# Eleven operations and waits moved by a place or two in a fused three-layer fp32 kernel

## The chip, the cores and the metric

One Trainium2 chip, of which the kernel uses one core. The time is the device time of one execution in microseconds (us), and the figure for the kernel is the median of its runs. One execution was also recorded by the hardware profiler. The engines are TensorE (PE in the profile), VectorE (DVE), ScalarE (ACT), GpSimd (POOL) and SyncE (SP), which here only issues transfers.

## The reference, cut to what matters

Three layers over one sequence of 512 positions and 1024 features, all in fp32:

```
x = first_block(x, c, ...)      # modulated norm; per head: causal conv + gated recurrence, stick-breaking
                                # attention; mix = sigmoid(ga)*y_a + sigmoid(gb)*y_b; x += gt1*(mix @ w_out);
                                # modulated norm; conv'd gated feed-forward; x += gt2*(... @ ffn_down)
x = x + hybrid_attn_pool(x)     # latent attention (8 heads, rotary part of 64) and a multiscale pool,
                                # gated by silu, one output projection
x = x + retention(x)            # bidirectional retention, 4 heads, group norm, silu gate, projection
return rms_norm(x, final_norm_g)
```

For the first block, with `c` the conditioning vector:

```
mod = c @ ada_w + ada_b;  sh1, sc1, gt1, sh2, sc2, gt2 = split(mod, 6)
h = rmsnorm(x, norm1_g) * (1 + sc1) + sh1
a = exp(log_a(r));  u = sqrt(1 - a*a) * (i * conv(xr));  hs[t] = a[t]*hs[t-1] + u[t];  y_a = hs * gelu(yr)
log_1mb = where(mask, log_beta - z, 0);  attn = exp(log_beta + suffix_sum(log_1mb)) under the mask
```

## The kernel before

**Layout.** Features lie on the 128 partitions, positions along the free dimension, so `x` is eight tiles of 128x512. Every fp32 operand of a projection is split into a high part (rounded to the matmul's type) and a low part (the rest), and a product is three matmuls: high x high, high x low, low x high. A *unit* is one 128-column slab of a weight matrix: eight rows `k` of three matmuls (lines 651 to 653), 24 in all, added up in one PSUM bank. `UNITS` lists all units in the order in which TensorE takes them; `PACKS` joins some small ones into one *entry* (one transfer, one split).

**Weights.** SyncE loads an entry into one of three `raw` slots as soon as GpSimd has split the entry three places before it (`w_split`). ScalarE writes the high half into the entry's *home* (line 1100, in `split_ahead`, which takes the entries in order and stops at one whose home is still read by a unit not yet passed), and GpSimd the low half in two instructions of 512 columns (lines 617 and 620). There are three homes, and two *spare* homes in some stretches. From `w_out` to `p_out` the spare homes lie in `qk_hl`, over the memory that before held the ring of `ada` slabs and the values `vtok`; their first users, `w_out` 3 and 4, have no earlier unit in `PRIOR` and wait for `acc_ready` 6 in place of it.

**Banks.** `BANK` gives each unit a PSUM bank, in turn from two banks (`lin`) or, in wide stretches, from five (`lin` and `big`). A unit waits until the earlier user of its bank has been read (`FREED`). For `xr` that is `conv_done`.

**First block.** The loop over heads in each engine's program runs one head ahead with q, k and v, and handles `g = h - 1` for `xr`, `yr`, `ga`, `gb`. On VectorE, head g needs `shifted_logs` (lines 1671 to 1682), `convolve` (1692), `mask_products` (1701), `decay` (1707 to 1709) and `recur` (1715 to 1741): seven operations up to `y_mixed` and then, after `av_done` and `gb_done`, four more that write `y_hi[:, g]` and `y_lo[:, g]` and raise `mixed`. The last head, g = 7, has a sequence of its own behind the loop. On the way VectorE also accumulates `c @ ada_w` in 48 steps (`accumulate`, line 1580); the last, `accumulate(NADA - 1)`, raises `acc_ready` to 6. TensorE starts `w_out` 0 to 2 with rows 0 to 6, puts head 7's products (line 777) behind the first of them, and then adds row 7 of each.

**Norms.** After each residual stage ScalarE squares the eight rows of `x` (line 1156), GpSimd adds squares 1 to 6 to the one of row 0 (`add_square`, line 595), and `norm_sum` on TensorE sums `sq_sum` (line 700) and the eighth square (line 702) over the partitions; ScalarE takes the root as a logarithm and an exponential (lines 1116 and 1119). `add_square(r, m)` stands in GpSimd's program behind the split of the entry that is m + 5 places after the stage's first. In the first block, `norm_apply` on VectorE and ScalarE then makes `h` row by row, and a `pair` of feed-forward units (lines 728 to 730) follows it row by row. Ahead of the retention layer (`a_out`, then `rq`), rows of `h` are written as the residuals come (`gain_high`, `gain_low`), and `rq` 0 waits row by row.

**Latent attention.** For each head h, TensorE takes units `kn`, `qn`, at odd h also `qr` (the rotary queries of the next two heads), then the products of head h - 2 (`latent_products`, lines 988 to 990, into `m_o`), `agate`, and then the four score blocks of head h (`latent_scores`, lines 974 to 978, into the three `big` banks in turn) between the four transposes of head h - 1's shares (`shares_turned`, line 957). Values `vn` come from two units; their fourth bank is `big[:, 2]`. VectorE subtracts the high parts (`values_low`, line 1940), turns and splits queries (`turn_queries`, lines 1916 to 1918; `queries_low`, line 1932) and gates the products (`mix_values`, line 2031); ScalarE then copies the high row (line 1399) and loads the exponential's table before it reads the shares.

Every operation raises a semaphore, and each engine runs its own program in order, so that the text order in each block is the order of the work.

Of the kernel before, what the change touches and what calls it, by code (L numbers as in the profile page):

```python
# [21 lines left out]
HEADS = 8  # L22
# [9 lines left out]
NR = 3  # L32
HOMES = 3
SPARE = 2
# [81 lines left out]
NADA = 48  # L116
# [5 lines left out]
UNIT = {(kind, j): n for n, (kind, j, _) in enumerate(UNITS)}  # L122
# [74 lines left out]
def build(nc, ada, weights, params, consts, rg_w, x_t, positions, inv_counts, out_t):  # L197
    ctx = ExitStack()
    with ctx:
# [388 lines left out]
        def _(pool):  # L588
# [8 lines left out]
            for e in range(NE):  # L597
                s = e % NR
                for r, f in enumerate(OUT_UNITS):
                    if e == PACK[UNIT[f]] + 6 + NR and r == 3:  # L600
                        add_square(r, 6)
# [20 lines left out]
                for r, f in enumerate(OUT_UNITS):  # L622
                    m = e - PACK[UNIT[f]] - (NR + SPARE if r < 3 else NR)
                    if 1 <= m < (7 if r < 3 else 6):
                        add_square(r, m)
# [10 lines left out]
        def _(pe):  # L636
# [323 lines left out]
            def latent_scores(h, b):  # L960

                q = 4 * h + b
                pe.wait_ge(qn_low, h + 1)
                pe.wait_ge(kn_low, h + 1)
                pe.wait_ge(k_low, 1)
                pe.wait_ge(q_low, h + 1)
                if h == 0:
                    pe.wait_ge(resp_done, 8)
                    pe.wait_ge(vn_low, 8)
                if q - 2 > 0:  # L970
                    pe.wait_ge(p_exp, q - 2)
                cols = slice(b * P, (b + 1) * P)
                out = big[:, q % 3]
                nc.tensor.matmul(out, qn_hi[:, cols], kn_hi, start=True, stop=False)
                nc.tensor.matmul(out, qn_hi[:, cols], kn_lo, start=False, stop=False)
                nc.tensor.matmul(out, qn_lo[:, cols], kn_hi, start=False, stop=False)
                nc.tensor.matmul(out, qr_hl[h % 4][:, cols], kr_hi, start=False, stop=False)
                nc.tensor.matmul(out, qr_hl[h % 4][:, cols], kr_lo, start=False, stop=True).then_inc(s_done, 1)
# [14 lines left out]
            for h in range(HEADS):  # L993
                g = h - 1
                unit("kn", h, lambda k: cq_hi[:, 3], lambda k: cq_lo[:, 3])
                unit("qn", h, CH, CL)
                if h % 2 and h < HEADS - 1:
                    unit("qr", (h + 1) // 2, CH, CL)
                if g > 0:
                    latent_products(g - 1)  # L1000
# [30 lines left out]
            pe.wait_ge(resa_done, 8)  # L1031
            for h in range(RH):
                for j in range(2):
                    unit("rq", 2 * h + j, H, L, ready=None if h or j else gained(3))
                    if h == 0 and j == 0:
                        norm_sum(2)
# [50 lines left out]
        def _(act):  # L1087
            issued = [0]

            def split_ahead(n, entries=NE):  # L1090

                while issued[0] < min(NE, PACK[n] + entries + 1) and (PRIOR[issued[0]] is None or PRIOR[issued[0]] < n):
# [3 lines left out]
                    if PRIOR[e] is not None:  # L1096
                        act.wait_ge(unit_done, PRIOR[e] + 1)
                    elif HOME[e] >= HOMES:
                        act.wait_ge(acc_ready, 6)
                    nc.scalar.activation(home(e)[0][:, 0:WIDTH[e]], raw[:, s, 0:WIDTH[e]], ACT.Copy).then_inc(w_high, 1)  # L1100
# [199 lines left out]
            act.wait_ge(root_done, counted(root_done))  # L1300
            act.wait_ge(att_t, HEADS)
# [250 lines left out]
        def _(dve):  # L1552
# [159 lines left out]
            def recur(g):  # L1712
# [19 lines left out]
                dve.wait_ge(y_mixed, counted(y_mixed))  # L1732
                dve.wait_ge(av_done, g + 1)
# [17 lines left out]
            for h in range(HEADS):  # L1751
# [30 lines left out]
                if g >= 0:  # L1782
# [4 lines left out]
                    recur(g)  # L1787
                    if h < HEADS - 1:
                        accumulate(ADA_FIRST + 4 * h + 3)
            g = HEADS - 1  # L1790
            convolve(g)
# [3 lines left out]
            decay(g)  # L1795
            dve.wait_ge(suffix_done, HEADS)
# [5 lines left out]
            accumulate(NADA - 1)  # L1802
# [249 lines left out]
            for h in range(HEADS):  # L2052
# [6 lines left out]
                dve.wait_ge(qn_low, counted(qn_low))  # L2059
                if h == 0:  # L2060
# [5 lines left out]
                if g > 0:  # L2066
                    mix_values(g - 1)
# [262 lines left out]
```

## Time and profile before

| | |
|---|---|
| median of 3 runs | 1707.73 us (1707.16 to 1708.38) |
| the profiled execution | 1710.79 us, span 1709.0 us |
| PE busy | 1653.0 us, 97% |
| DVE, ACT, POOL busy | 982.8, 801.3, 785.1 us |
| mean granted TensorE clock | 0.988 of full speed |
| read from HBM | 163.52 MB, 97 GB/s |

The span is the time from the first to the last instruction of the profiled execution; its own time is a little longer, and both lie above the median of the runs. A row of a timeline gives the start, the length, the engine, the line and the operation, and in square brackets how long the engine had been idle before and what released it. Times within the span are us from its start.

### The profile page before, as it was taken

To read this page: it belongs to the slowest core of one execution; us is meant where nothing else is said; L and a number is where in the kernel's file an instruction comes from. 1 tells how busy PE (TensorE), PEld (TensorE's weight loads), DVE (VectorE), ACT (ScalarE), POOL (GpSimd) and SP (SyncE) were. 2 spreads that over 40 slices of the span, in tenths; PEclk is the share of its full clock that TensorE was granted. 3 is DMA by queue.
4 is the path that set the end of the run, shared out by engine and by line. 5 is a ranking of instruction groups with operands and counts; after the bars stand their busy time and mean duration, and the time that the engine had idled before them with its cause. 6 is when DMAs were issued, how large, how long until landed. Compare 5 with 4: busy or idle time off the path is not lost.

```text
span 1709.0 us, 19726 instructions
## 1 busy us (share of the span) xinstructions
PE 1653.0 (97%) x7340; PEld 1345.3 (79%) x7340; DVE 982.8 (58%) x1170; ACT 801.3 (47%) x1005; POOL 785.1 (46%) x577
## 2 busy tenths in 40 slices
PE   3999999999989999999999999999999999999997
PEld 2778787877768888888887888777878888888885
DVE  6676788777637817715643767566436554155541
ACT  2565565666434425414442233676653544244442
POOL 1244443444455545554563544455573252543425
PEclk7999999999989999999999999999999999999999
DMA  9333333232222232232322322211222131321312
GB/s 367 123 123 124 123 111 124 94 128 87 85 94 98 95 101 89 99 123 99 99 86 68 111 95 71 72 42 56 75 86 76 50 109 50 99 99 50 99 50 74
DMA packets 46463, 166.89 MB, mean 98 GB/s; under 512 B 5153, under 2 KB 5281, under 8 KB 45857
## 3 DMA queue, kind: packets, MB, share of 16 engines
q1 hardware_dynamic: 46368, 165.63, 28.7%
q8 instruction: 59, 0.97, 0.2%
q14 instruction: 36, 0.29, 0.1%
HBM read 163.52 MB, written 2.10 MB: 97 GB/s over the span
## 4 chain that ended last, share of the span: by engine, by line
PE 89%; DVE 4%; POOL 3%; issue 1%; ACT 1%; DMA 1%; SPq 0%; POOLq 0%; DVEq 0%; ACTq 0%
PE lin L651 16%; PE lin L653 16%; PE lin L652 16%; PE big L651 7%; PE big L653 7%; PE big L652 7%; DVE scr L1580 1%; POOL sq_sum L595 1%; PE big L757 1%; PE m_o L777 1%; PE big L768 1%; PE big L770 1%; PE big L1065 1%; PE big L1063 1%; PE big L1064 1%
## 5 line engine op out<-in xcount | busy, mean ns | idle before, releaser
L617 POOL TENSOR_TENSOR w_lo<-raw,w_hi 128x512 fp32r<-128x512 f32 x200 | 283.1, 1415 | 647.4 <-ACT w_hi L1100 647.4
L651 PE MATMUL lin<-h_hi,w_hi 128*128 128x512 f32 x936 | 368.3, 394 | 4.5 <-POOL w_lo L620 1.8
L653 PE MATMUL lin<-h_hi,w_lo 128*128 128x512 f32 x936 | 364.6, 390 | 0.0
L652 PE MATMUL lin<-h_lo,w_hi 128*128 128x512 f32 x936 | 364.4, 389 | 0.0
L620 POOL TENSOR_TENSOR w_lo<-raw,w_hi 128x512 fp32r<-128x512 f32 x209 | 301.5, 1443 | 14.4 <-ACT w_hi L1100 14.4
L1100 ACT ACTIVATE w_hi<-raw 128x1024 fp32r<-128x1024 f32 (+1 forms) x209 | 217.6, 1041 | 159.8 <-PE m_b L669 50.3
L651 PEld LDWEIGHTS lin<-h_hi,w_hi 128*128 128x128 f32 x936 | 175.8, 188 | 42.4 <-issue 3.4
L653 PEld LDWEIGHTS lin<-h_hi,w_lo 128*128 128x128 f32 x936 | 175.7, 188 | 37.1
L652 PEld LDWEIGHTS lin<-h_lo,w_hi 128*128 128x128 f32 x936 | 175.9, 188 | 36.3 <-issue 0.7
L617 POOL TENSOR_TENSOR qk_hl<-raw,qk_hl 128x512 fp32r<-128x512 f32 x43 | 59.6, 1387 | 159.0 <-ACT qk_hl L1100 159.0
L651 PE MATMUL lin<-y_hi,w_hi 128*128 128x512 f32 x260 | 101.6, 391 | 0.0
L652 PE MATMUL lin<-y_lo,w_hi 128*128 128x512 f32 x260 | 101.2, 389 | 0.0
L653 PE MATMUL lin<-y_hi,w_lo 128*128 128x512 f32 x260 | 101.2, 389 | 0.0
L1100 ACT ACTIVATE qk_hl<-raw 128x1024 fp32r<-128x1024 f32 (+1 forms) x44 | 46.3, 1052 | 60.0 <-DVE x L1885 33.2
L651 PE MATMUL big<-h_hi,qk_hl 128*128 128x512 f32 x184 | 72.0, 391 | 0.0
L653 PE MATMUL big<-h_hi,qk_hl 128*128 128x512 f32 x184 | 71.6, 389 | 0.0
L652 PE MATMUL big<-h_lo,qk_hl 128*128 128x512 f32 x184 | 71.6, 389 | 0.0
L1867 DVE SCALAR_TENSOR_TENSOR scr<-big,par,scr 128x511 f32<-128x511 f32 (+1 forms) x58 | 43.5, 750 | 48.0 <-ACT scr L1321 36.3
L620 POOL TENSOR_TENSOR qk_hl<-raw,qk_hl 128x512 fp32r<-128x512 f32 x44 | 61.5, 1397 | 1.0 <-ACT qk_hl L1100 1.0
L606 POOL TENSOR_TENSOR scr<-scr,small 128x512 f32<-128x512 f32 x32 | 32.3, 1041 | 54.3 <-DVE small L2083 54.3
L651 PEld LDWEIGHTS lin<-y_hi,w_hi 128*128 128x128 f32 x260 | 48.8, 188 | 10.3 <-DVE y_lo L2179 0.4
L653 PEld LDWEIGHTS lin<-y_hi,w_lo 128*128 128x128 f32 x260 | 48.8, 188 | 10.3
(493 smaller groups left out, 3435.9 us busy)
## 6 DMA issues: line engine op xcount, KB each, us to landing
raw<-weights SPq DMA_DIRECT2D x245, 512.0 KB, 3.5
slab<-ada SPq DMA_DIRECT2D x32, 512.0 KB, 4.1
scr<-ada SPq DMA_DIRECT2D x16, 512.0 KB, 6.3
raw<-weights SPq DMA_DIRECT2D x10, 256.0 KB, 2.6
x<-x_t SPq DMA_DIRECT2D x2, 1024.0 KB, 6.0
out_t<-scr SPq DMA_DIRECT2D x8, 256.0 KB, 2.6
raw<-weights SPq DMA_DIRECT2D x4, 448.0 KB, 3.3
rgw<-rg_w SPq DMA_DIRECT2D x1, 1024.0 KB, 7.1
```

Source lines behind the costliest of these rows:

```text
L595: nc.gpsimd.tensor_tensor(sq_sum[:], sq_sum[:], sq_act[:, m % 2], ALU.add).then_inc(x_summed, 1)
L606: nc.gpsimd.tensor_tensor(p_sb[:, b], p_sb[:, b], sm(STAT + 4 + b).broadcast_to([P, T]), ALU.mult).then_inc(p_ready, 1)
L617: nc.gpsimd.tensor_tensor(lo[:, 0:4 * P], raw[:, s, 0:4 * P], hi[:, 0:4 * P].bitcast(F32), ALU.subtract).then_inc(w_half, 1)
L620: nc.gpsimd.tensor_tensor(lo[:, at:w], raw[:, s, at:w], hi[:, at:w].bitcast(F32), ALU.subtract).then_inc(w_split, 1)
L651: nc.tensor.matmul(psum_of(n), wh, hi(k), start=(k == 0), stop=False)
L652: nc.tensor.matmul(psum_of(n), wh, lo(k), start=False, stop=False)
L653: last = nc.tensor.matmul(psum_of(n), wl, hi(k), start=False, stop=(k == nk - 1))
L757: last = nc.tensor.matmul(big_f[:, COL[j]:COL[j] + KW[j]], A(S1["k"], g)[:, j * P:(j + 1) * P], A(S1["q"], g)[:, j * P:T], start=True, sto ...
L768: nc.tensor.matmul(big_f[:, o:o + KW[i]], sel, lm_hi[:, COL[i]:COL[i] + KW[i]], start=(i == j), stop=False)
L770: last = nc.tensor.matmul(big_f[:, o:o + KW[i]], sel, lm_lo[:, COL[i]:COL[i] + KW[i]], start=False, stop=(i == TB - 1))
L1100: nc.scalar.activation(home(e)[0][:, 0:WIDTH[e]], raw[:, s, 0:WIDTH[e]], ACT.Copy).then_inc(w_high, 1)
L1867: v.scalar_tensor_tensor(out=o[:, s:T], in0=psum_of(n)[:, 0:T - s], scalar=p_("ffn_conv_w", 48 * (2 - s) + half + c), in1=o[:, s:T], op0=M ...
```

## The change

Eleven places, all of them order or waits; no arithmetic operation is added or removed.

1. The sixth square sum (`add_square(r, 6)`, r < 3) goes in front of the split of the entry behind which it stood.
2. The first head's scores wait for all low values (`vn_low` 8) only at the third block, whose bank the values used; the first two don't.
3. In the attention loop TensorE takes `latent_products` before the `qr` unit, and VectorE `mix_values` before `values_low`, `queries_low` or `turn_queries`.
4. The wait for all eight residuals of `a_out` goes from before `rq` 0 to before `rq` 1.
5. ScalarE's split of `w_out` 4 (the second spare home) waits for `av_done` 8 too, since `acc_ready` 6 no longer implies it.
6. The last head's exponential gets its table loaded behind the root, before the wait for `att_t`.
7. `recur` is cut in two, `recur` up to `y_mixed` and `mix`. In the loop's last turn `convolve(7)` stands between them.
8. `accumulate(NADA - 1)` goes from behind the last `recur` to behind the last `decay`.

```diff
@@ gpsimd
-                    if e == PACK[UNIT[f]] + 6 + NR and r == 3:
+                    if e == PACK[UNIT[f]] + 6 + (NR + SPARE if r < 3 else NR):
                         add_square(r, 6)
...
-                    if 1 <= m < (7 if r < 3 else 6):
+                    if 1 <= m < 6:
                         add_square(r, m)
@@ tensor
                 if h == 0:
                     pe.wait_ge(resp_done, 8)
-                    pe.wait_ge(vn_low, 8)
+                    if b == 2:
+                        pe.wait_ge(vn_low, 8)
...
                 unit("qn", h, CH, CL)
+                if g > 0:
+                    latent_products(g - 1)
                 if h % 2 and h < HEADS - 1:
                     unit("qr", (h + 1) // 2, CH, CL)
-                if g > 0:
-                    latent_products(g - 1)
                 unit("agate", h, H, L)
...
-            pe.wait_ge(resa_done, 8)
             for h in range(RH):
                 for j in range(2):
+                    if h == 0 and j == 1:
+                        pe.wait_ge(resa_done, 8)
                     unit("rq", 2 * h + j, H, L, ready=None if h or j else gained(3))
@@ scalar
                     elif HOME[e] >= HOMES:
                         act.wait_ge(acc_ready, 6)
+                        if HOME[e] > HOMES:
+                            act.wait_ge(av_done, HEADS)
...
             nc.scalar.activation(tmp[:, 0], tmp[:, 0], ACT.Sqrt).then_inc(root_done, 1)
             act.wait_ge(root_done, counted(root_done))
+            exp_and_log()
             act.wait_ge(att_t, HEADS)
@@ vector
                 v.tensor_tensor(A(S1["ya"], g), tmp[:, 0], SGA, M).then_inc(y_mixed, 1)
                 dve.wait_ge(y_mixed, counted(y_mixed))
+
+            def mix(g):
+
                 dve.wait_ge(av_done, g + 1)
...
                     decay(g)
                     recur(g)
+                    if h == HEADS - 1:
+                        convolve(h)
+                    mix(g)
                     if h < HEADS - 1:
                         accumulate(ADA_FIRST + 4 * h + 3)
             g = HEADS - 1
-            convolve(g)
             dve.wait_ge(z_done, HEADS)
             dve.wait_ge(ln_done, HEADS)
             shifted_logs()
             decay(g)
+            accumulate(NADA - 1)
             dve.wait_ge(suffix_done, HEADS)
...
             mask_products()
             recur(g)
-            accumulate(NADA - 1)
+            mix(g)
...
+                if g > 0:
+                    mix_values(g - 1)
                 if h == 0:
                     values_low(0)
                 elif h % 2 == 0:
                     queries_low(h // 2)
                 elif h < HEADS - 1:
                     turn_queries((h + 1) // 2)
-                if g > 0:
-                    mix_values(g - 1)
```

## Rows read from the trace of the kernel before

**Rows 1.** The page, first and fourth parts.

```profile
PE 1653.0 (97%) x7340; PEld 1345.3 (79%) x7340; DVE 982.8 (58%) x1170; ACT 801.3 (47%) x1005; POOL 785.1 (46%) x577
...
PE 89%; DVE 4%; POOL 3%; issue 1%; ACT 1%; DMA 1%; SPq 0%; POOLq 0%; DVEq 0%; ACTq 0%
```

**Rows 2.** Waits of TensorE: for whom, us in total, times, longest.

```profile
PE m_a L700 <- POOL sq_sum L595: 3.7, 2, 2.4
...
PE m_a L957 <- issue: 2.2, 3, 0.9
...
PE lin L651 <- DVE scr_r L2055: 1.6, 3, 0.5
```

**Rows 3.** Timeline of TensorE, last head to the first feed-forward pair.

```profile
425.81 0.47 PE L651 MATMUL lin<-h_hi,w_hi 128*128 128x512 f32 x1 [1.71 <-DVE scr L1692]
...
447.09 2.42 PE L777 MATMUL m_o<-scr,slab 128*128 128x512 f32 x8 [0.81 <-DVE scr L1701]
...
462.27 0.50 PE L651 MATMUL big<-y_hi,qk_hl 128*128 128x512 f32 x1 [1.16 <-POOL qk_hl L620]
...
492.18 1.96 PE L700 MATMUL m_a<-sq_sum,cst 128*128 128x512 f32 x2 [2.38 <-POOL sq_sum L595]
493.94 1.91 PE L702 MATMUL m_a<-sq_act,cst 128*128 128x512 f32 x2
...
500.08 0.76 PE L728 MATMUL big<-h_hi,qk_hl 128*128 128x512 f32 x1 [2.54 <-DVE h_lo L1607]
```

**Rows 4.** Timeline of VectorE, last head.

```profile
423.35 2.32 DVE L1692 SCALAR_TENSOR_TENSOR scr<-lin,par,scr 128x511 f32<-128x511 f32 x3
...
441.53 1.49 DVE L1797 TENSOR_TENSOR scr<-scr,big 128x1280 f32<-128x1280 f32 x1 [2.67 <-PE big L770]
...
447.07 1.63 DVE L1715 TENSOR_TENSOR tmp<-tmp,scr 128x512 f32<-128x512 f32 x1
...
450.42 0.69 DVE L1721 TENSOR_TENSOR tmp<-tmp 128x512 f32<-128x512 f32 x1
...
456.96 1.28 DVE L1580 SCALAR_TENSOR_TENSOR scr<-slab,par,scr 128x1024 f32<-128x1024 f32 x1
```

**Rows 5.** Timeline of ScalarE, last head to the first norm's logarithm.

```profile
416.58 0.78 ACT L1269 ACTIVATE scr<-lin,par 128x512 f32<-128x512 f32 x1 [0.28 <-PE lin L653]
...
443.10 1.28 ACT L1302 ACT_TABLE_LOAD   x1 [1.66 <-DVE scr L1797]
...
458.55 2.15 ACT L1100 ACTIVATE qk_hl<-raw 128x1024 fp32r<-128x1024 f32 x2 [11.80 <-DVE small L1584]
...
490.75 0.63 ACT L1156 ACTIVATE sq_act<-x 128x512 f32<-128x512 f32 x1 [2.43 <-issue]
...
495.95 0.69 ACT L1116 ACTIVATE rstd<-m_a,eps 128x512 f32<-128x512 f32 x1 [3.49 <-PE m_a L702]
```

**Rows 6.** Timeline of GpSimd, same stretch.

```profile
446.83 1.33 POOL L617 TENSOR_TENSOR w_lo<-raw,w_hi 128x512 fp32r<-128x512 f32 x1 [8.20 <-ACT w_hi L1100]
...
488.39 1.28 POOL L617 TENSOR_TENSOR w_lo<-raw,w_hi 128x512 fp32r<-128x512 f32 x1 [2.46 <-ACT w_hi L1100]
```

**Rows 7.** Windows: length, TensorE busy (instructions), granted clock, DMA share, GB/s.

```profile
503.00:504.00 1.00, 1.00 (x3) 0.50 0.04 12
```

**Rows 8.** Timeline of the attention, TensorE and VectorE.

```profile
1085.64 0.47 PE L974 MATMUL big<-scr_r 128*128 128x512 f32 x1 [1.07 <-DVE y_lo L1940]
...
1114.24 3.03 DVE L1932 TENSOR_TENSOR sq_r<-rstd,sq_r 64x512 fp32r<-64x512 f32 x2 [2.05 <-ACT sq_r L1392]
1117.31 0.69 DVE L2031 TENSOR_TENSOR tmp<-m_o,scr 128x512 f32<-128x512 f32 x1
```

**Rows 9.** Timeline at `rq` 0 and the third norm sum.

```profile
1272.26 0.50 PE L651 MATMUL lin<-h_hi,w_hi 128*128 128x512 f32 x1 [0.85 <-DVE x L2093]
...
1275.31 1.57 DVE L1614 SCALAR_TENSOR_TENSOR h_lo<-x,par,h_hi 128x512 fp32r<-128x512 f32 x1 [3.11 <-ACT h_hi L1124]
...
1279.32 1.12 PE L700 MATMUL m_a<-sq_sum,cst 128*128 128x512 f32 x2 [1.30 <-POOL sq_sum L595]
```

## The prediction

> **What bounds the kernel now.** I read the page's first and fourth parts, then TensorE's waits, then the timeline of each engine around every wait. The page says TensorE is busy for 97% of the span and carries 89% of the chain that ended last [rows 1]. So only TensorE's idle time is for sale, 56 us of it. The waits table [rows 2] and the timeline [rows 3, 8, 9] give the stalls beside the edits; I take them in order of time. 7340 matmuls in 1653 us [rows 1] are 0.23 us apart, though the long ones are drawn about 0.4 to 0.5 long; so a stall costs its idle figure plus about 0.17, the overlap lost at the restart. A unit of 24 matmuls takes 5.44 us by that spacing.
>
> **Last head: convolution before mixing.** `ga` of head 7 takes the bank that `xr` of head 7 leaves, so it waits for the last convolution, 1.71 idle [rows 3]. The convolution starts at 423.35, though ScalarE's first tap began at 416.58 and lasts 0.78: VectorE was at the four mixing operations of head 6, 2.6 us [rows 4, 5]. With them swapped the convolution ends near 423.0, under `yr`, and the stall of 1.71 + 0.17 goes. Mixing now follows; its only readers are the `gb` sigmoid and the seventh row of `w_out`, both over 10 us later. VectorE does the same work up to the shifted logs, so these start where they did, give or take 1 us.
>
> **Table load, modulation step, second sum.** All behind `ga` comes 1.8 earlier: the suffix matmuls, and VectorE's add at 441.53 [rows 4] at about 439.8. The moved modulation step (1.28) fits before it, since VectorE idles 2.67 there [rows 4]. After the add ScalarE loads a table for 1.28 at 443.10 and only then runs the exponential [rows 5]; loaded right after the root, it lies in the wait of 1.66 in front of that row. So the mask products end 3.0 to 3.1 early, near 444.0, and TensorE, at 444.3 by then, doesn't stall 0.81 before head 7's products [rows 3]. A rule of the Trainium skill (ScalarE: Activation LUTs, What ACT_TABLE_LOAD costs) adds a drain to each load, 2.66 us in all; the trace shows 1.28 and no gap behind it. By the page this edit would be worth 1.4 more to ScalarE, but TensorE would gain nothing further, being the later one.
>
> **Spare homes.** The split of `w_out` 3 goes into a spare home and waits on `acc_ready`: ScalarE sits idle 11.80 until 458.55, behind the modulation step at 456.96 [rows 4, 5], and TensorE then stalls 1.16 at 462.27 [rows 3]. With the step done near 438.8, ScalarE splits `w_out` 2 at 442.6 and `w_out` 3 at 443.7. `w_out` 4 waits, by the added `av_done`, for the products that end near 446.5; behind it in ScalarE's queue stands only the first square, wanted after 457, so that wait costs nothing. TensorE gets unit 3 with no stall. Three stalls gone are 1.71 + 0.81 + 1.16 + 3 x 0.17 = 4.2 us.
>
> What speaks against it: GpSimd now runs splits (1.33 each half) under head 7's recurrence. A two-input operation on SBUF takes 1.63 while GpSimd runs (447.07, beside its split from 446.83) and 0.69 without it (450.42) [rows 4, 6]. Two more such operations fall under the longer run, so the last row of `y` comes only 3.1 - 1.9 = 1.2 early, near 455.7; TensorE wants it after 14 more products, at 456.1. That fits by 0.4. The Trainium skill (GPSIMD Engine Reference, Specifications) says that GpSimd shares its SBUF interfaces with VectorE and contends with instructions of two SBUF inputs; the rows agree, 1.63 against 0.69, and by this rule every one of the recurrence's operations could stretch, which is the first rival below.
>
> **Sixth square sum.** Today it stands behind the split of the twelfth entry of the stage. GpSimd idles 2.46 before that split, waiting for ScalarE, and only then splits and sums; `norm_sum` waits 2.38 for it [rows 3, 6]. In front of the split it fits into that idle time: its square is ready a table load and a split earlier. It delays no split. Then what comes last is the eighth square: its row starts 0.95 after TensorE ended (489.80, which is 492.18 less 2.38) and ends 1.58 after [rows 3, 5]. The second product of `norm_sum` then takes 0.9 at full clock (half of its 1.91 at half clock [rows 3]), so the logarithm starts 2.6 after TensorE's last unit, where it started 495.95 - 489.80 = 6.15 after [rows 5]. Gain 3.5, say 3.6 to 3.3. GpSimd's queue keeps up: two halves and a sum are 3.8 us for each unit of 5.44 us, and it no longer starts with a backlog of four splits.
>
> Behind the logarithm stands the first `ff` pair, which starts at 500.08 at half clock [rows 3] and runs so (0.50 at 503 [rows 7]) for about 13 matmuls, 0.2 lost at each, 2.6 less what VectorE's pace would cost anyway, some 2.2. The idle time ahead of the pair stays 2.54, but the one before `norm_sum` is gone. Bounds 0 and 2.2; I take 0.7, nearer to nothing, since the clock is low now after just such an idle time. At the second norm the sum is covered by `kr`: nothing. **First part: 4.2 + 3.5 + 0.7 = 8.4.**
>
> **Attention.** TensorE stalls 1.07 at 1085.64 for the last value row [rows 8]. With the wait only at the third block, the first two need nothing of it. VectorE's maxima still stand behind the low values and the gate: they come 0.9 early, and everything of head 1 hangs on them. Gain 0.9, bounds 0.2 and 1.2. In even heads VectorE mixes after the low queries (3.03 from 1114.24), then ScalarE's high row and table load wait, and TensorE stalls 0.9 at the third turned share [rows 2, 8]. Mixing first takes that slow pair off the chain; it needs products that ended near 1113.3, and the low queries still start when ScalarE hands them over, so they lose nothing. Heads 2 and 4 gain 0.87 each. In odd heads the rotated queries' unit waits 0.5 for the low key (heads 1, 3 and 5 [rows 2]); products in between cover it in heads 3 and 5. There VectorE's turning ends 2.2 later, about 0.5 before the gate wants it: no cost by these rows, up to 0.5 each if GpSimd stretches it. **Sum 0.9 + 2 x 0.87 + 2 x 0.53 = 3.7**, bounds 1.5 and 4.3.
>
> **Last norm stage.** `rq` 0 stalls 0.85 for all eight residuals [rows 9]. Let through, it meets its last row of `h`, whose low part is written at 1275.31 + 1.57 = 1276.88 [rows 9]; TensorE would want it at 1276.0 and now wants it at 1277.0. So this stall only moves: 0, upper bound 0.9. But then `norm_sum` waits 1.30 for the sixth sum [rows 9], which now comes before the split in front of it, near 1276.3: gain 1.3 + 0.2. **Sum 1.5**, bounds 1.0 and 2.4.
>
> Together 8.4 + 3.7 + 1.5 = 13.6. The profiled execution had a span of 1709.0 and took 1710.79 itself; the span becomes 1695.4. The runs' median was 1707.73, so I forecast 1694.1.
>
> **Rivals.** (1) Contention: GpSimd stretches five more operations of the recurrence by 0.95, not two; the last row comes at 453.9 + 4.75 = 458.6, TensorE stalls about 2.5, gain 11.1, time 1696.6. For it: a continuous GpSimd run of some 8 us. Against: the products of `w_out` leave 0.4 spare, and operations reading PSUM are not slowed. (2) In attention the stalls come back one step on, at the exponentials or at kn, since ScalarE and VectorE there are linked to TensorE with about 1 us to spare: the 3.7 shrink to 1, time 1696.8. (3) GpSimd or the weights' arrival still bounds `w_out`, so that the sum comes early but the backlog stays: first part 4 in place of 8.4, time 1698.5. (4) The change doesn't do what it says: each stall is replaced by the next one, as at `rq` 0, everywhere: 1707.7. (5) Slower: the early convolution blocks VectorE in its queue, in front of mixing and logs, until ScalarE has begun `xr` 7. It began 4.1 before VectorE was free; past that each us is paid once. Slower than before needs 4.1 + 13.6, so an `xr` some 18 us late, and its weights were there without a wait.
>
> **Chances.** Forecast 0.64 (gain 12 to 16.5), (1) 0.11, (2) 0.11, (3) 0.09, (4) 0.03, (5) 0.02. A measurement here can tell 0.2%, 3.4 us. The first four are faster by more: 0.95; same 0.03; slower 0.02. Low end: all upper bounds, 4.2 + 3.6 + 2.2 + 4.3 + 2.4 = 16.7, and half a us for the spread of runs, so 1690.5; the high end takes in (1), (2) and (3) with some room, 1699.8.
>
> **What the profile after would show.** No idle time at head 7's `ga`, at its products and at `w_out` 3; the split of `w_out` 3 near 444; `norm_sum`'s first product right behind the last `w_out` unit; the log near 488; no stall at the first scores and at the rotated queries of heads 3 and 5; the stall of `rq` 0 moved to its last row. I am wrong if the last row of `y` comes after 456, if the sums of GpSimd still end last, or if the pair's half clock lasts longer than before.

## The result, and the profile after

The changed kernel takes 1700.21 us (median of 4 runs, 1699.81 to 1701.61) against 1707.76 for the kernel before on the same chip (4 runs, 1707.16 to 1708.38). The ratio is 0.9954, with a 95% interval of 0.9941 to 0.9966: faster, by 7.55 us. The forecast was 1694.1, and its range ended at 1699.8, just below what was measured. The profiled execution has a span of 1699.8 and took 1701.61 itself; by spans the gain is 9.2.

The page after, first and fourth parts, answering [rows 1]:

```profile
PE 1653.3 (97%) x7340; PEld 1347.5 (79%) x7340; DVE 988.4 (58%) x1170; ACT 801.5 (47%) x1005; POOL 790.1 (46%) x577
...
PE 93%; DVE 5%; ACT 1%; DMA 1%; issue 1%; POOL 0%; SPq 0%; POOLq 0%; DVEq 0%; ACTq 0%
```

The instructions are the same in number. VectorE is 5.6 us busier and GpSimd 5.0 for the same work; the rows of the last head below show where a large part of it arises. GpSimd has left the critical chain (3% to 0%), and VectorE's share of it has grown (4% to 5%).

TensorE's waits after (for whom, us in total, times, longest), answering [rows 2]:

```profile
PE big L728 <- DVE h_lo L1612: 3.3, 1, 3.3
PE lin L651 <- DVE y_lo L1749: 1.9, 1, 1.9
...
PE m_o L777 <- DVE scr L1706: 0.8, 1, 0.8
PE lin L651 <- DVE scr_r L2066: 0.5, 1, 0.5
PE m_a L957 <- issue: 0.4, 1, 0.4
```

The 3.7 us for the sixth square sum are gone. So are 1.8 of the 2.2 at the turned shares and 1.1 of the 1.6 at the rotated queries. Two rows are new or larger: 1.9 for `y_lo`, the last row of `y`, and 3.3 in front of the first feed-forward pair where 2.54 stood.

TensorE's timeline after, from the last head to the unit behind the first feed-forward pair, answering [rows 3]:

```profile
445.29 2.42 PE L777 MATMUL m_o<-scr,slab 128*128 128x512 f32 x8 [0.75 <-DVE scr L1706]
...
459.12 0.47 PE L651 MATMUL lin<-y_hi,w_hi 128*128 128x512 f32 x1 [1.86 <-DVE y_lo L1749]
...
461.93 0.63 PE L651 MATMUL big<-y_hi,qk_hl 128*128 128x512 f32 x1
...
490.09 1.02 PE L700 MATMUL m_a<-sq_sum,cst 128*128 128x512 f32 x2
491.87 1.12 PE L702 MATMUL m_a<-sq_act,cst 128*128 128x512 f32 x2 [0.77 <-ACT sq_act L1160]
...
497.95 0.76 PE L728 MATMUL big<-h_hi,qk_hl 128*128 128x512 f32 x1 [3.27 <-DVE h_lo L1612]
...
510.57 0.39 PE L651 MATMUL lin<-h_hi,w_hi 128*128 128x512 f32 x1
```

Of the stalls that the prediction meant to remove, `ga` and `w_out` 3 have gone from the timeline, and head 7's products still wait 0.75 (0.81 before). A new one of 1.86 stands at row 7 of `w_out`. `w_out` 3 starts at 461.93, only 0.34 earlier than before.

VectorE after, answering [rows 4]; the first two rows belong to the mixing of head 6, the third to the decay of head 7, and the last one to the first norm:

```profile
424.00 1.81 DVE L1745 TENSOR_TENSOR tmp<-tmp,scr 128x512 f32<-128x512 f32 x1
425.85 1.40 DVE L1747 CAST y_hi<-tmp 128x512 fp32r<-128x512 f32 x1
...
434.75 1.40 DVE L1712 TENSOR_SCALAR tmp<-tmp 128x512 f32<-128x512 f32 x1
...
441.07 1.49 DVE L1808 TENSOR_TENSOR scr<-scr,big 128x1280 f32<-128x1280 f32 x1
...
445.27 1.65 DVE L1720 TENSOR_TENSOR tmp<-tmp,scr 128x512 f32<-128x512 f32 x1
446.96 1.65 DVE L1723 SCALAR_TENSOR_TENSOR tmp<-tmp 128x512 f32<-128x512 f32 x1
448.64 1.67 DVE L1726 TENSOR_TENSOR tmp<-tmp 128x512 f32<-128x512 f32 x1
450.34 1.40 DVE L1728 TENSOR_SCALAR tmp<-tmp 128x512 f32<-128x512 f32 x1
451.77 2.19 DVE L1730 TENSOR_TENSOR_SCAN tmp<-tmp 128x512 f32<-128x512 f32 x1
454.00 1.60 DVE L1733 TENSOR_TENSOR tmp<-tmp,scr 128x512 f32<-128x512 f32 x1
...
458.28 0.69 DVE L1749 TENSOR_TENSOR y_lo<-tmp,y_hi 128x512 fp32r<-128x512 f32 x1
...
494.55 2.26 DVE L1606 SCALAR_TENSOR_TENSOR tmp<-x,small,rstd 128x512 f32<-128x512 f32 x2 [3.44 <-ACT rstd L1123]
```

GpSimd and ScalarE in the same stretch, answering [rows 6] and [rows 5]:

```profile
445.04 1.34 POOL L617 TENSOR_TENSOR w_lo<-raw,w_hi 128x512 fp32r<-128x512 f32 x1 [7.75 <-ACT w_hi L1104]
446.33 1.73 POOL L620 TENSOR_TENSOR w_lo<-raw,w_hi 128x512 fp32r<-128x512 f32 x1
448.02 1.74 POOL L617 TENSOR_TENSOR qk_hl<-raw,qk_hl 128x512 fp32r<-128x512 f32 x1
449.72 1.74 POOL L620 TENSOR_TENSOR qk_hl<-raw,qk_hl 128x512 fp32r<-128x512 f32 x1
...
452.85 2.21 POOL L620 TENSOR_TENSOR qk_hl<-raw,qk_hl 128x512 fp32r<-128x512 f32 x1
...
486.46 1.29 POOL L595 TENSOR_TENSOR sq_sum<-sq_sum,sq_act 128x512 f32<-128x512 f32 x1 [0.56 <-ACT sq_act L1160]
...
492.99 1.27 POOL L617 TENSOR_TENSOR w_lo<-raw,w_hi 128x512 fp32r<-128x512 f32 x1 [1.64 <-ACT w_hi L1104]
```

```profile
444.99 1.06 ACT L1104 ACTIVATE qk_hl<-raw 128x1024 fp32r<-128x1024 f32 x1
```

The high half of `w_out` 3 is at 444.99, 1.0 later than the prediction's "near 444". GpSimd runs six halves without a gap (one is left out above), 445.04 to 455.06: two each of `w_out` 2, 3 and 4. Read the two queues side by side: VectorE's first three operations start 1.68 to 1.70 apart, GpSimd's 1.69 to 1.70 from 446.33 to 451.41, where alone a VectorE operation of this kind takes 0.69 and GpSimd steps by 1.25. They take turns. The `tensor_scalar` is drawn 1.40 and the scan 2.19; without GpSimd beside them they take 0.43 and 1.22 (e1, below).

The clock (length, TensorE busy, granted clock, DMA share, GB/s), answering [rows 7], here behind the new stall:

```profile
461.00:462.00 1.00, 1.00 (x4) 0.50 0.00 0
```

TensorE stood idle for 1.86, ran six matmuls, and then ran at half clock (granted clock 0.50, the lower of its two levels, 1.2 GHz) from 460.5 to 463.9: eight matmuls 0.43 apart where they are 0.23 apart elsewhere, 1.6 us lost. Before, this stretch was at full clock.

The rest of the timeline, answering [rows 8] and [rows 9]:

```profile
1089.33 0.47 PE L651 MATMUL lin<-cq_hi,w_hi 128*128 128x512 f32 x1 [0.52 <-DVE scr_r L2066]
...
1269.50 0.50 PE L651 MATMUL lin<-h_hi,w_hi 128*128 128x512 f32 x1 [0.95 <-DVE h_lo L1619]
...
1270.30 1.02 PE L700 MATMUL m_a<-sq_sum,cst 128*128 128x512 f32 x2
```

No stall at the first scores. The stall of `rq` 0 has moved to its last row, and `norm_sum` stands right behind it.

**Where the 9.2 us are.** I measure each point from the start of head 6's scan, the last one before the edits (416.13 before, 416.34 after), so that the start of the program drops out. From there to `w_out` 3 it is 46.14 before and 45.59 after. To the end of `w_out`: 73.67 and 73.75 (73.5 and 73.75 if both are counted to the next matmul; see the table). To the first pair: 83.95 and 81.61. To the unit behind it (513.84 before, 510.57 after): 97.71 and 94.23, a gain of 3.5 where 8.4 was forecast. From that unit to the third `norm_sum` (1279.32 and 1270.30): 765.48 and 759.73, a gain of 5.75. The rest gives 0.2, and the late start takes 0.2.

### The profile page after: what moved, and what is told of

Same layout as the page of the kernel before. It is cut to its first block, busy times and chain, and to the rows that moved or that the text cites. A ratio compares the mean times of both kernels' runs of the same rounds, so it can differ in the third digit from the quotient of the medians.

```text
span 1699.8 us, 19723 instructions
## 1 busy us (share of the span) xinstructions
PE 1653.3 (97%) x7340; PEld 1347.5 (79%) x7340; DVE 988.4 (58%) x1170; ACT 801.5 (47%) x1005; POOL 790.1 (46%) x577
## 4 chain that ended last, share of the span: by engine, by line
PE 93%; DVE 5%; ACT 1%; DMA 1%; issue 1%; POOL 0%; SPq 0%; POOLq 0%; DVEq 0%; ACTq 0%
PE lin L651 17%; PE lin L653 17%; PE lin L652 17%; PE big L651 7%; PE big L653 7%; PE big L652 7%; DVE scr L1585 1%; PE big L757 1%; PE m_o L777 1%; PE big L1067 1%; PE big L1066 1%; PE big L1065 1%; DMA scr<-ada 1%; PE big L770 1%; PE big L768 1%
```

## The experiments

All times are against the kernel before on the same chip. Beside the changed kernel that one had a median of 1707.76, beside e1 to e4 1708.04, beside e5 to e8 1708.38 and beside e9 to e12 1708.14, so a difference between the times of two changed kernels can be off by up to 0.6 us. The table holds the points just named, each in us after head 6's scan, read from the timeline of each kernel's one profiled execution. The end of `w_out` is the start of `norm_sum` where that follows at once; where it waits (before, e4, e5, e10, e11) it is the drawn end of the last matmul, about 0.16 later than the next would have started.

| kernel | scan at | `w_out` 3 | end of `w_out` | first pair | unit behind |
|---|---|---|---|---|---|
| before | 416.13 | 46.14 | 73.67 | 83.95 | 97.71 |
| changed | 416.34 | 45.59 | 73.75 | 81.61 | 94.23 |
| e1 | 415.33 | 42.84 | 70.08 | 77.94 | 90.98 |
| e2 | 414.67 | 42.86 | 70.23 | 78.09 | 90.69 |
| e3 | 415.67 | 46.14 | 73.48 | 81.34 | 94.50 |
| e4 | 415.08 | 46.19 | 73.69 | 82.28 | 94.73 |
| e5 | 415.16 | 44.93 | 72.29 | 82.09 | 94.66 |
| e6 | 417.79 | 44.85 | 72.05 | 79.91 | 93.43 |
| e7 | 415.23 | 42.80 | 70.00 | 77.88 | 89.97 |
| e8 | 414.98 | 42.69 | 69.94 | 77.79 | 90.58 |
| e9 | 416.72 | 42.81 | 70.01 | 77.87 | 91.00 |
| e10 | 416.39 | 46.18 | 73.69 | 82.30 | 94.66 |
| e11 | 415.44 | 46.15 | 73.64 | 82.26 | 94.75 |
| e12 | 416.31 | 42.70 | 69.91 | 78.78 | 89.89 |

**e1: hold back the splits of `w_out` 3 and 4 until the last row of `y` is written.** All else as in the changed kernel.

```
                     elif HOME[e] >= HOMES:
                         act.wait_ge(acc_ready, 6)
+                        act.wait_ge(mixed, HEADS)
                         if HOME[e] > HOMES:
                             act.wait_ge(av_done, HEADS)
```

> The changed kernel, with ScalarE's splits of w_out 3 and 4 held until head 7's last mixed row is written (one more wait, on `mixed` 8). My theory: the GpSimd splits that now run under head 7's recurrence stretch it, the last row comes after TensorE wants it, and that stall also lets the clock fall. Then the recurrence has only the split of w_out 2 beside it, its last row comes near 455 instead of 459, TensorE has no stall of 1.9 there and no half clock from 460 to 463, w_out 3's split just fits, and the time is 3 to 4 us below the changed kernel's: 1696 to 1697. Rival (GpSimd's queue bounds the w_out stage, so what is gained there is lost again at the norm): within 1 us of 1700.2.

Measured 1697.38 (1696.67 to 1698.32), before 1708.04, ratio 0.9939 (0.9926 to 0.9951): 2.8 us less than the changed kernel. VectorE in e1:

```profile
447.62 0.69 DVE L1727 TENSOR_TENSOR tmp<-tmp 128x512 f32<-128x512 f32 x1
448.35 0.43 DVE L1729 TENSOR_SCALAR tmp<-tmp 128x512 f32<-128x512 f32 x1
448.81 1.22 DVE L1731 TENSOR_TENSOR_SCAN tmp<-tmp 128x512 f32<-128x512 f32 x1
450.07 0.69 DVE L1734 TENSOR_TENSOR tmp<-tmp,scr 128x512 f32<-128x512 f32 x1
...
453.43 0.69 DVE L1750 TENSOR_TENSOR y_lo<-tmp,y_hi 128x512 fp32r<-128x512 f32 x1
```

The four operations are back at their short times (3.03 together against 6.86), the last row ends at 454.12, and TensorE has no stall at row 7 or at `w_out` 3. The stall before head 7's products is still there (0.76). `w_out` ends 3.7 earlier than in the changed kernel by the table. So the early splits cost the changed kernel what its early convolution, table and modulation step had won.

**e9: the same hold on GpSimd alone.** ScalarE writes the high rows early, as in the changed kernel; only GpSimd's half waits.

```
+                if e == PACK[UNIT[("w_out", 3)]]:
+                    pool.wait_ge(mixed, HEADS)
                 pool.wait_ge(w_high, e + 1)
```

> The changed kernel with one more wait: GpSimd starts w_out 3's low half only when head 7's last mixed row is written (`mixed` 8). ScalarE's high halves and the transfers stay as early as in the changed kernel. Tells apart who stretches the recurrence. If it is GpSimd: the operations behind the second are back to 0.69, 0.43 and 1.23, the last row comes near 454 to 455, TensorE's stall of 1.9 is gone, time 1696.5 to 1697.5. Rival (ScalarE's high halves or the transfers stretch them): the operations stay at 1.4 to 2.2 and the time at 1700.

Measured 1698.42 (1696.56 to 1698.82), before 1708.14, ratio 0.9943 (0.993 to 0.9955): 0.9 above the range expected, with runs that overlap those of e1. VectorE and GpSimd in e9:

```profile
449.74 0.43 DVE L1730 TENSOR_SCALAR tmp<-tmp 128x512 f32<-128x512 f32 x1
450.20 1.23 DVE L1732 TENSOR_TENSOR_SCAN tmp<-tmp 128x512 f32<-128x512 f32 x1
```

```profile
455.60 1.29 POOL L619 TENSOR_TENSOR qk_hl<-raw,qk_hl 128x512 fp32r<-128x512 f32 x1 [7.17 <-DVE y_lo L1751]
```

Counted from the scan, every point is where e1 has it, within 0.1. The profiled span is 1.4 longer than e1's, and the scan starts 1.4 later. ScalarE's two high halves run inside the recurrence here (445.35 and 448.20) and stretch nothing. It is GpSimd that does.

**e2: the modulation step back behind the last mixing, the rest of the change kept.** The added wait for `av_done` goes with it.

```
             decay(g)
-            accumulate(NADA - 1)
             dve.wait_ge(suffix_done, HEADS)
...
             mix(g)
+            accumulate(NADA - 1)
```

> The changed kernel with the last modulation step back at its old place behind head 7's mixing, and without the added av_done wait; all else changed. My theory (contention and clock): the last row comes near 454, the split of w_out 3 follows the step, so TensorE stalls about 1 at w_out 3 in place of 1.9 at the last row and keeps its clock: 2 to 3.5 us below the changed kernel, 1697 to 1698. Rival (the prediction's own term: the early step is worth the 1.16 stall at w_out 3 and more): 1 to 4 us above the changed kernel, 1701 to 1704.

Measured 1697.67 (1696.48 to 1699.61), before 1708.04, ratio 0.9943 (0.9929 to 0.9956). TensorE in e2:

```profile
457.53 0.50 PE L651 MATMUL big<-y_hi,qk_hl 128*128 128x512 f32 x1 [0.92 <-POOL qk_hl L620]
```

The stall of 0.92 at `w_out` 3 is the one that the early step was to remove. It is back, and still the kernel is 2.5 us faster than the changed one: head 7's products no longer wait (the step isn't in front of the add any more), and the splits come after the recurrence. With the other moves kept, this one costs more than it brings.

**e5: the moves of the last head alone** (convolution, table, modulation step, split of `recur`). The changed kernel with the others undone, of which two stand here:

```
-                    if e == PACK[UNIT[f]] + 6 + (NR + SPARE if r < 3 else NR):
+                    if e == PACK[UNIT[f]] + 6 + NR and r == 3:
...
-                    if h == 0 and j == 1:
-                        pe.wait_ge(resa_done, 8)
```

> The changed kernel with only its last-head edits: early convolution, late mixing, table load, early modulation step, av_done wait; the square sum, the attention and rq edits are undone. My theory now (GpSimd's splits stretch the recurrence, the stall that follows lets the clock fall): the 1.8 us won at ga are paid back by the stall at row 7 and by half clock behind it, so within 0.7 us of the kernel before, 1707.3 to 1708.7. The prediction's term: 4.2 us, 1703.8.

Measured 1708.12 (11 runs, 1706.76 to 1709.65), before 1708.38 (15 runs), ratio 0.9996 (0.9987 to 1.0005): nothing. TensorE in e5:

```profile
457.93 0.47 PE L651 MATMUL lin<-y_hi,w_hi 128*128 128x512 f32 x1 [1.85 <-DVE y_lo L1747]
...
489.82 1.50 PE L700 MATMUL m_a<-sq_sum,cst 128*128 128x512 f32 x2 [2.37 <-POOL sq_sum L595]
491.11 1.92 PE L702 MATMUL m_a<-sq_act,cst 128*128 128x512 f32 x2
```

This execution is the fastest of e5's eleven (1706.76). In it the clock didn't fall behind the stall of 1.85, and `w_out` ends 1.4 earlier by the table. But the norm's four products and the units behind them then ran at half clock (2 us windows show 0.50 from 492 to 500), and the unit behind the pair stands at 94.66, where e4, e10 and e11, which have none of the head's edits, have 94.66 to 94.75. What the head gained was given back at the norm in this execution; the others have no profile.

**e3: the sixth square sum alone**, the rest as before.

```
-                    if e == PACK[UNIT[f]] + 6 + NR and r == 3:
+                    if e == PACK[UNIT[f]] + 6 + (NR + SPARE if r < 3 else NR):
...
-                    if 1 <= m < (7 if r < 3 else 6):
+                    if 1 <= m < 6:
```

> The kernel before with only the sixth square sum moved. The prediction's terms: 3.3 to 3.5 at the first norm, 1.5 at the third, 0 to 2.2 of clock: 4.8 to 7, time 1701 to 1703. Rival (with the old backlog of four splits in GpSimd's queue the sum still comes late): 2 us or less at the first norm, time 1704.5 to 1706.

Measured 1705.73 (11 runs, 1704.63 to 1706.53), before 1708.04 (17 runs), ratio 0.9985 (0.9976 to 0.9994): 2.3 us, where 4.8 to 7 was expected. The time lies in the rival's range, but not for the rival's reason: the sum is early, and TensorE waits for it at no norm. From the unit behind the pair to the third `norm_sum` it gains 1.3 (764.17 against 765.48); the other 1.0 is left for the first norm.

**e4: the attention edits alone** (the bank wait at the scores, mixed rows ahead, rotated queries behind the products), the rest as before.

```
+                if g > 0:
+                    latent_products(g - 1)
                 if h % 2 and h < HEADS - 1:
                     unit("qr", (h + 1) // 2, CH, CL)
-                if g > 0:
-                    latent_products(g - 1)
...
+                if g > 0:
+                    mix_values(g - 1)
                 if h == 0:
                     values_low(0)
```

> The kernel before with only the attention's edits: the wait for the low values at the third score block, products before qr, mixing before the low or turned queries. By the trace of the changed kernel this is worth 4.3 us: 1703.4, between 1703 and 1704. Rival (the stalls come back one step on when nothing ahead has moved): 1 us, 1706.7.

Measured 1703.45 (7 runs, 1702.34 to 1706.47), before 1708.04, ratio 0.9973 (0.9962 to 0.9984): 4.6 us. From the unit behind the pair to the third `norm_sum` it gains 4.36 (761.12). But the rows of its first norm, which it doesn't touch, show something else:

```profile
491.15 1.12 PE L700 MATMUL m_a<-sq_sum,cst 128*128 128x512 f32 x2 [2.38 <-POOL sq_sum L595]
492.11 1.02 PE L702 MATMUL m_a<-sq_act,cst 128*128 128x512 f32 x2
```

The same program in the same place: 1.96 and 1.91 at half clock in the profile of before [rows 3], 1.12 and 1.02 at full clock here, and also in e10 and e11. The unit behind the pair is at 94.7 in these three and at 97.71 in the profile of before. So 3.0 us of the gain by spans lay in the particular execution that was profiled. Against these three, the early sum of e3 (94.50) gains 0.2 in this stage, not the 3.2 that it shows against the profile of before.

**e11: the scores' bank wait alone.**

```
-                    pe.wait_ge(vn_low, 8)
+                    if b == 2:
+                        pe.wait_ge(vn_low, 8)
```

> The kernel before with only the first head's wait for the low values moved to the third score block. The prediction's term 0.9; by the changed kernel's trace 1.05 us, 1707.0 to 1707.4. Rival (the maxima behind the low values on VectorE give it back at the next head): under 0.3.

Measured 1706.52 (11 runs, 1705.91 to 1708.93), before 1708.14 (21 runs), ratio 0.9994 (0.9986 to 1.0003), so by time it isn't told from nothing (the median is 1.6 lower, where 0.7 to 1.1 was expected). By the trace the stall at the scores is gone, and the third `norm_sum` comes 1.0 earlier (764.51 against 765.48).

**e10: the wait at `rq` 0 alone.**

```
-            pe.wait_ge(resa_done, 8)
...
+                    if h == 0 and j == 1:
+                        pe.wait_ge(resa_done, 8)
```

> The kernel before with only the wait for the eight residuals moved to behind rq 0. The prediction's term: 0, the stall moves from before rq 0 to its last row; time within 0.4 of before. Rival (the stall of 0.85 goes): 0.9 less, and norm_sum waits longer for the sixth sum, so even then 0.

Measured 1709.31 (11 runs, 1707.89 to 1710.57), before 1708.14, ratio 1.0006 (0.9997 to 1.0015): 1.2 above before, where 0.4 at most was expected. TensorE in e10:

```profile
1274.21 0.50 PE L651 MATMUL lin<-h_hi,w_hi 128*128 128x512 f32 x1 [0.81 <-DVE h_lo L1615]
...
1276.57 2.07 PE L700 MATMUL m_a<-sq_sum,cst 128*128 128x512 f32 x2 [1.39 <-POOL sq_sum L595]
```

The stall moves to the last row, as forecast. What was not forecast: two stalls, 0.81 and 1.39, now stand 2.4 us apart instead of 7.1, and behind them the norm's products run at half clock. The stretch from the third to the last `norm_sum` is 1.7 longer in this execution (418.94, 417.25 before). Alone, this edit is worth nothing or slightly less; with the early sum the second stall is gone and the price too (417.09 in the changed kernel).

**e6: fill the stall at row 7.** The changed kernel with eight more matmuls of 128x512 into a bank that nobody reads; the result stays the same.

```
             pe.wait_ge(gates_read, HEADS)
+            idle_work(m_a[:], 8)
             for m in range(8):
```

> The changed kernel with 8 added matmuls of 128x512 (their result is overwritten unread) in front of row 7 of w_out, where TensorE stalls 1.9 us for head 7's last row. They cost nothing there if they lie in the stall, and keep the array busy. If the half clock from 460 to 463 comes from the stall, it goes: 1.3 to 1.7 us below the changed kernel, 1698.6 to 1698.9. Rival (the clock falls for another reason, or the added matmuls push the work back): 1700 to 1701.

Measured 1700.06 (1699.19 to 1702.25), before 1708.38, ratio 0.995 (0.9937 to 0.9962): the same as the changed kernel, so the forecast of a gain missed. TensorE in e6:

```profile
458.55 2.02 PE L737 MATMUL m_a<-y_hi,sel_r 128*128 128x512 f32 x8
```

They fill the stall (row 7 starts at 460.47), the clock stays at 1.00, and `w_out` ends 1.7 earlier by the table. Half of that is gone again at the pair, which takes 13.52 to the unit behind it where the changed kernel takes 12.62, and the medians show none of it. The profiled execution is also the slowest of the five (1702.25). How often the clock falls behind this stall, with one profile for each kernel, stays open.

**e7: e1 with the wait ahead of the pair filled.** Twelve such matmuls behind the norm's `modulation(5)`.

```
             norm_sum(0)
             modulation(5)
+            idle_work(m_o[:], 12)
```

> The kernel with the held splits (first experiment, 1697.4) and 12 added matmuls of 128x512 (result overwritten unread) behind the last modulation step, in TensorE's idle 3.3 us before the first feed-forward pair. Theory: the pair then runs at full clock and at VectorE's pace, 1.5 to 2.5 us better, 1695.0 to 1695.9, and the runs lie within 1 us of each other, since what spreads them is where the clock falls. Rival (the clock costs nothing there, as the pair waits for rows anyway): 1697.4 with the old spread.

Measured 1696.28 (1695.61 to 1697.49), before 1708.38, ratio 0.9926 (0.9914 to 0.9939), the fastest of all kernels here, 3.9 us below the changed one. The extra over e1 is 1.1, where 1.5 to 2.5 was expected. TensorE in e7:

```profile
493.11 0.47 PE L728 MATMUL big<-h_hi,qk_hl 128*128 128x512 f32 x1 [0.39 <-DVE h_lo L1619]
```

The pair starts no earlier (77.88 and 77.94 after the scan), but at full clock (1.00 in every window from 484 to 504), and the unit behind it comes 1.0 sooner. So a pair at half clock cost only about 1.0 here. That VectorE's pace limits it otherwise is my reading and was not tested.

**e8: e1 with the mixing of head 6 behind the shifted logs**, to take it out of GpSimd's way.

```
                     if h == HEADS - 1:
                         convolve(h)
-                    mix(g)
+                    else:
+                        mix(g)
...
             shifted_logs()
+            mix(g - 1)
```

> The held splits, and head 6's mixing moved again, from before head 7's shifted logs to behind them. In the changed kernel GpSimd stretches this mixing (1.81 and 1.40 us for operations of 0.69 and 0.43), so logs and decay end 1.4 late and TensorE still stalls 0.75 before head 7's products. Theory: that stall goes, 0.7 to 1 us below 1697.4. Rival (the logs are stretched in its place): 1697.4, within 0.3.

Measured 1696.70 (1696.38 to 1698.88), before 1708.38, ratio 0.9932 (0.9919 to 0.9944). VectorE in e8:

```profile
428.14 2.44 DVE L1688 TENSOR_TENSOR cq_lo<-scr,cq_hi 128x1280 fp32r<-128x1280 f32 x1
...
431.35 0.69 DVE L1746 TENSOR_TENSOR tmp<-tmp,scr 128x512 f32<-128x512 f32 x1
432.07 0.43 DVE L1748 CAST y_hi<-tmp 128x512 fp32r<-128x512 f32 x1
```

The mixing is short again (0.69 and 0.43 against 1.81 and 1.40), but the logs' last operation is now 2.44, where it was 1.49: the logs now stand beside GpSimd's splits and are stretched in the mixing's place. The stall before head 7's products falls from 0.76 to 0.63, and the 0.7 us below e1 lie within the spread of the runs.

**e12: e7 and e8 together.**

```
+                        act.wait_ge(mixed, HEADS)
...
+            idle_work(m_o[:], 12)
...
+            mix(g - 1)
```

> Held splits, head 6's mixing behind the shifted logs, and 12 added matmuls before the first feed-forward pair, together. If the three are independent: 1697.4 - 0.7 - 1.1 = 1695.5 or a little less, the runs within 1.5 us, and faster than both the kernel before and the changed one. Rival (two of them share one stall): 1696.3.

Measured 1697.14 (1695.97 to 1697.55), before 1708.14, ratio 0.9936 (0.9924 to 0.9949). No better than either: the two don't add, and the rival's 1696.3 wasn't reached either. In its trace the clock fell while the added matmuls ran, so they held the pair up by 0.9 (78.78 after the scan), though the unit behind it stands at 89.89, with e7.

## Why the prediction was wrong

**The step that failed: "Two more such operations fall under the longer run, so the last row of `y` comes only 3.1 - 1.9 = 1.2 early, near 455.7 ... That fits by 0.4."** It ended at 458.97. Two things make up the 3.3. Four further operations were stretched, not two: beside two plain ones (1.67 and 1.60 for 0.69) also the `tensor_scalar` (0.43 to 1.40) and the scan (1.22 to 2.19), and these two cost 1.9 together. And the recurrence started at 445.27, 1.3 later than forecast. The mixing of head 6, moved behind the convolution, fell beside GpSimd's splits (1.81 and 1.40 for 0.69 and 0.43, 2.1 in all), so the shifted logs began 2.1 later after the scan, against "these start where they did, give or take 1 us". Head 7's first decay operation was stretched too (1.40 at 434.75 for 0.43), and the four small products at line 1683 were 0.9 shorter than before. TensorE itself was ready at 457.26, not 456.1, since head 7's products had waited for the same late chain; the rest of the delay made the stall of 1.86, and behind it the clock cost another 1.6 in the profiled execution. So the term of 4.2 for the three stalls came to nothing: `w_out` ends at 73.75 after the scan, 73.67 before, and e5 measures 0.3 for these edits alone. Held apart (e1, e9), `w_out` ends at 70.0 to 70.1, 3.4 to 3.6 earlier, most of the 4.2. That is the two stalls at `ga` and at `w_out` 3. The third, before head 7's products, stays in every kernel with the early modulation step (0.63 to 0.76), since VectorE's chain comes later than forecast; in e2, without that step, it is gone, but 0.92 is back at `w_out` 3. No run has all three stalls gone. Of the prediction's own three signs of being wrong, the first came true: the last row came after 456.

Rival (1) named just this mechanism and its 458.6, but priced it at 1696.6, because it left the clock, the head 6 mixing and the norm out. That its 458.6 lies so near 458.97 is in part luck: it counted five further operations (4.75) and no late start, and the runs had four (3.8) and a start 1.3 late. Its chance of 0.11 was too small: the row 447.07 of [rows 4] beside 446.83 of [rows 6] already showed the stretching, and the spare time set against it was 0.4. The Trainium skill (SBUF — State Buffer, Who interferes with whom) says that a cast or a `tensor_scalar` can enter a mode in which it takes both port pairs, so that one such operation and a GpSimd operation shut each other out entirely, by the order in which they start. By that rule the trace agrees: 0.43 became 1.40 beside a GpSimd half (`tensor_scalar` at 450.34, beside the half from 449.72).

**Sixth square sum, 3.5: mis-sized.** The sum does stand ahead of the split (486.46), and `norm_sum` follows `w_out` at once, as forecast. From the end of `w_out` to the logarithm it was 6.15 before and is 3.01 now (2.85 counted alike, from the drawn end; forecast 2.6). But the 6.15 held the norm's products at half clock, which they are not in e4, e10 and e11: there it is 4.5. And the first two norm operations of VectorE, now beside a GpSimd split at 492.99, take 2.26 for 1.54, so the pair waits 3.27 in place of 2.54. Between the two, 0.9 to 1.0 is left at the pair, and 0.2 behind it (e3 against e4), since in e3 the clock is low from the start of the pair and for longer. By medians e3 has 1.0 for this norm. Why this is more than the 0.2 of the profiles stays open.

**Clock of the pair, 0.7:** 12.62 from the pair to the unit behind it, where it was 13.76 in the profile of before, so 1.1 by that count, and -0.2 against the 12.4 of e4, e10 and e11. The forecast took one execution for the rule; e7 shows that full clock is worth 1.0.

**Attention, 3.7:** right in mechanism and nearly in size, 4.4 by e4's trace, 4.6 by its median. The scores give 1.0 (0.9 forecast), heads 2 and 4 give 0.88 and 0.87, heads 3 and 5 give 0.8 each where 0.53 was forecast. Rival (2) did not happen: nothing came back at the exponentials.

**Last norm stage, 1.5:** 1.4 (5.75 less the 4.36 of e4), by e3 nearly all of it the sum. "So this stall only moves: 0" held for the stall; in e10's profile, without the early sum, the stretch behind it is even 1.7 longer, at half clock.

**From span to median:** the forecast was the median less a gain that was read from an execution of 1710.79. Of the 3.0 us by which that one stood behind its like at the first norm, some went into the sum. The gain by spans is 9.2, by medians 7.55.

In sum 13.6 was forecast: 8.4 + 3.7 + 1.5. By the profiles it came to 3.5 + 4.4 + 1.4, 9.2 before rounding, of which 3.0 is the profiled execution of before. By the medians, the head's edits alone (e5) give 0.3, the sum (e3) 2.3 and the attention (e4) 4.6, 7.2 together, near the 7.55 of all at once. Of the 6.0 that are missing, the head's term is 3.9 (4.2 forecast, 0.3 measured). The first norm with its clock was 3.2 too high (3.5 + 0.7 forecast, 1.0 left by the medians), and the attention 0.9 too low.

## What to carry to other kernels

Before moving a transfer or split earlier, list every VectorE operation that will then run beside GpSimd, price each one that works on SBUF alone at about 1.0 us more (as measured here beside GpSimd operations of 128x512), cheap casts and scans too (only the reciprocal was not stretched here), and only then compare with the time when the result is wanted; if less than that is to spare, hold the early work back until the chain is through, since early isn't better than in time. Where idle time is removed next to other idle time, read the same stretch in more than one execution: the profile of before was slower by 3 us in one stage than the same instructions in three other kernels. A sign of it was its time, 1710.79 against a median of 1707.73.

## What the runs showed of the hardware

VectorE and GpSimd, both at 128x512 in 32 bits from SBUF, take turns one operation at a time: a `tensor_tensor` 0.69 to 1.65, a cast or `tensor_scalar` 0.43 to 1.40, a scan 1.22 to 2.19, a GpSimd half from 1.25 to 1.7. The increment is near 0.96 for all of them (0.91 to 0.98 in head 7's recurrence, once 1.12), whatever they cost alone. Not every operation is stretched. The two of the shifted logs that have an operand in PSUM took 1.49 in the changed kernel beside GpSimd (428.01 and 429.53), as the add at 441.07 did without it, and the reciprocal took 3.35 both with two whole GpSimd halves beside it (435.50 in the kernel before) and with only the end of one (436.18 in the changed kernel); the two halves beside it took 1.29 and 1.28.

The clock granted at one place differs between executions of the same instructions: the first norm's products ran at half clock in the profile of before and at full clock in e4, e10 and e11, whose edits lie behind them. Of 21 runs of the kernel before beside e9 to e12, seven were at a mean clock of 0.991 with 1706.7 us on average, two at 0.990 with 1708.0, ten at 0.989 with 1708.6, two at 0.988 with 1710.2. Of the 11 runs of e3 none was above 0.990, and of the 11 of e5 one was at 0.990, while e4 and e11, which leave the first norm alone, had seven of 18 at 0.991, and e7, which fills the wait ahead of the pair, four of five. That a removed stall can be paid for in granted clock is what these counts suggest; why the clock falls in one execution and not in the next was not tested.
